# Clearing the expert output in HBM during the recurrence instead of the input projection

### What does this kernel compute?

```python
def hybrid_layer(x, c, ...):
...
    h = rms_norm_2(x, norm1_g) * (1 + sc1) + sh1
    z = h @ w_in
    q, k, v, iq, ik, iw, zr, ga, gr = jnp.split(z, IN_SPLITS, axis=-1)
    hs = lambda t: t.reshape(B, S, N_ATTN_HEADS, ATTN_HEAD_DIM)
    attn = dsa_sparse_attention(hs(q), hs(k), hs(v), iq.reshape(B, S, IDX_HEADS, IDX_DIM), ik, iw, rel_bias)
    rw = rwkv7_branch(zr, tshift_mu, decay_w0, decay_up, iclr_a0, iclr_up, gate_up,
                      k_k, k_a, r_k, lnx_g, lnx_b).astype(x.dtype)
    mixed = jax.nn.sigmoid(ga) * (attn @ w_attn_br) + jax.nn.sigmoid(gr) * (rw @ w_rwkv_br)
    x = x + g1 * (mixed @ w_out)
    h2 = rms_norm_2(x, norm2_g) * (1 + sc2) + sh2
    x = x + g2 * moe_ffn(h2, router_w, router_bias, exp_gate, exp_up, exp_down, sh_gate, sh_up, sh_down)
    return x

def rwkv7_branch(z, ...):
...
    y = wkv7_scan(r, decay, k, v, -kk, kk * a)
```

### What does the change do?

The 18 stores to `expert_out` move from SyncE's program in the input projection to SyncE's program in the second block of the recurrence, ahead of the load of the attention branch weight, and their end is waited for at the end of that block. SyncE's four weight loads in the input projection, which were written out one by one with four stores behind each, become a loop of two turns with two loads each. Nothing that is computed changes.

```diff
--- before.py
+++ after.py
@@ -1162,7 +1162,6 @@
     v_mm, v_out = sig("v2_summed"), sig("v2_out")
     rel_ms, rel_in, toe_mm, toe_sb, toe_dma = sig("relb_set"), K.dma_signal("relb_landed"), sig("toe_summed"), sig("toe_copied"), K.dma_signal("toe_moved")
     K.toe_dma = toe_dma
-    filled = sig("expert_out_filled")
 
     with nc.Block() as block:
         @block.tensor
@@ -1203,25 +1202,19 @@
 
         @block.sync
         def _(sp):
-            parts = [LANE * lane + t for lane in range(UNROLL) for t in range(8, LANE, NT)]
-
-            def fill(count):
-                for _ in range(count):
-                    n = parts.pop(0)
-                    filled.by(sp.dma_start(d["expert_out"][n:n + NT].rearrange("b p n -> p b n"), K.res[:, :, :]), 16)
-
             base = K.ws_issued
-            for n in range(4):
-                sp.wait_ge(summed.sem, 4 * n + 4)
-                K.ws_landed[(base + n) % 2].by(sp.dma_start(K.ws[:, (base + n) % 2, :], d["w_in2"][2 + n]), 16)
-                fill(4)
+            with sp.Fori(0, 2) as i:
+                for s in range(2):
+                    sp.wait_ge(summed.sem, i * 8 + (4 * s + 4))
+                    src = d["w_in2"][bass.ds(i * 2 + (2 + s), 1)].rearrange("a p n -> (a p) n")
+                    sp.dma_start(K.ws[:, (base + s) % 2, :], src).then_inc(K.ws_landed[(base + s) % 2].sem, 16)
+            for s in range(2):
+                K.ws_landed[(base + s) % 2].n += 32
             K.ws_issued += 4
             stream(K, sp, d["w_in2"][6])
-            fill(len(parts))
             stream(K, sp, d["w_v2"])
             for m in range(2):
                 K.gw_in[m].by(sp.dma_start(K.gw[:, m, :], d["w_gate_a"][m]), 16)
-            sp.wait_ge(filled.sem, filled.n)
 
         @block.scalar
         def _(act):
@@ -1529,7 +1522,7 @@
     gsig, g_mm, g_out = s("gate_sigmoid"), s("gate_summed"), s("gate_out")
     cumul, cmin, expd = s("decay_cumulated"), s("decay_before"), s("decay_exps")
     ksq, ss_mm, floored, nrm, made = s("k_squared"), s("k_squares_summed"), s("k_squares_floored"), s("k_norm"), s("chunk_operands")
-    bo_in, bo_mm = s("bonus_in"), s("bonus_summed")
+    bo_in, bo_mm, filled = s("bonus_in"), s("bonus_summed"), s("expert_out_filled")
 
     EARLY_R = 3
 
@@ -1883,7 +1876,10 @@
 
         @block.sync
         def _(sp):
+            for n in [LANE * lane + t for lane in range(UNROLL) for t in range(8, LANE, NT)]:
+                filled.by(sp.dma_start(d["expert_out"][n:n + NT].rearrange("b p n -> p b n"), K.res[:, :, :]), 16)
             K.attn_in.by(sp.dma_start(K.h[:, :, :].rearrange("p k t -> p (k t)"), d["w_attn_br"]), 16)
+            sp.wait_ge(filled.sem, filled.n)
 
         @block.scalar
         def _(act):
```

### What did one profiled run look like?

The page is one execution under the profiler, slowest core; times in us unless marked ns, Lnnn a source line. Parts: engine busy times, 40 slices in busy tenths (PEclk is TensorE's granted clock), DMA queues, the critical chain, the costliest instruction groups (busy, mean ns, idle before and its releaser), DMA issues. The chain is left out here.

```text
span 2496.8 us, 25488 instructions
## 1 busy us (share of the span) xinstructions
PE 2275.4 (91%) x9835; PEld 1130.6 (45%) x9835; DVE 862.4 (35%) x1468; ACT 485.3 (19%) x937; POOL 385.9 (15%) x755
## 2 busy tenths in 40 slices
PE   6998988999998998999967999888879999999985
PEld 3443654443443443444334488535434444444432
DVE  3456843222221130001888533423711111111116
ACT  2013552111110011001235422101011111111111
POOL 0004000400000000000000000000044444444424
PEclk9999999999999998998868999998989999999997
DMA  8502002455424113981202100302089999899867
GB/s 365 208 37 82 29 1 90 154 196 181 146 86 156 47 68 127 382 312 47 76 9 91 63 3 3 135 34 84 1 352 394 413 383 375 335 415 376 360 254 284
DMA packets 68553, 446.42 MB, mean 179 GB/s; under 512 B 12227, under 2 KB 12883, under 8 KB 43505
## 3 DMA queue, kind: packets, MB, share of 16 engines
q0 software_dynamic: 36176, 254.42, 25.8%
q1 hardware_dynamic: 32290, 190.78, 19.8%
HBM read 416.27 MB, written 73.45 MB: 196 GB/s over the span
## 5 line engine op out<-in xcount | busy, mean ns | idle before, releaser
L2533 PE MATMUL psum<-arena 128*64 128x512 f32 (+1 forms) x1088 | 360.6, 595 | 0.8 <-DMA arena<-in_exp_gu,arena 0.8
L938 PE MATMUL psum<-arena 128*128 128x512 f32 x704 | 307.2, 596 | 3.3 <-PEq L870 3.3
L2533 PEld LDWEIGHTS psum<-arena 128*64 128x64 f32 (+1 forms) x1088 | 138.8, 164 | 186.1 <-issue 185.1
L938 PEld LDWEIGHTS psum<-arena 128*128 128x128 f32 x704 | 133.3, 191 | 177.2 <-issue 177.2
L2524 PE MATMUL psum<-arena 128*64 128x512 f32 (+1 forms) x544 | 186.2, 598 | 1.2 <-ACT arena L2566 1.2
L1177 PE MATMUL psum<-arena 128*128 128x512 f32 x384 | 166.9, 597 | 3.6 <-ACTq L1228 3.6
L1068 PE MATMUL psum<-arena 128*128 128x512 f32 x352 | 153.5, 598 | 7.0 <-PEq L157 7.0
L997 DVE SCALAR_TENSOR_TENSOR arena<-psum,arena 128x511 f32<-128x511 f32 x88 | 66.0, 750 | 253.3 <-ACT arena L972 251.7
L2594 DVE TENSOR_TENSOR arena<-arena,psum 128x256 f32<-128x256 f32 x51 | 21.5, 421 | 342.0 <-ACT arena L2562 342.0
L833 PE MATMUL psum<-arena 128*128 128x512 f32 x256 | 113.0, 601 | 8.8 <-DMA arena<-in_w_out 8.1
L2524 PEld LDWEIGHTS psum<-arena 128*64 128x64 f32 (+1 forms) x544 | 68.5, 163 | 113.2 <-issue 111.8
(11 more groups left out here) (508 smaller groups left out, 2956.7 us busy)
## 6 DMA issues: line engine op xcount, KB each, us to landing
scratch_expert_out<-arena SPq DMA_DIRECT2D x18, 2048.0 KB, 18.6
scratch_expert_out<-arena SPq DMA_DIRECT2D x51, 512.0 KB, 9.3
arena<-in_w_ada SPq DMA_DIRECT2D x12, 2048.0 KB, 16.7
arena<-in_ada_w POOLq DMA_DIRECT2D x12, 2048.0 KB, 8.4
arena<-in_w_up SPq DMA_DIRECT2D x22, 1024.0 KB, 4.8
arena<-in_w_in SPq DMA_DIRECT2D x9, 2048.0 KB, 9.1
arena<-in_w_down SPq DMA_DIRECT2D x5, 2048.0 KB, 8.2
arena<-in_w_o SPq DMA_DIRECT2D x2, 2048.0 KB, 8.2
```

Of the source, the lines that this page charges most:

```text
L938: last = pe.matmul(K.bank[2 * (n % 3) + half], w[:, k, P * half:P * half + P], K.h[:, k, :], start=(k == 0), stop=(k == KD - 1))
L2533: last = pe.matmul(K.bank[2 + s][r, :], xt[:, s, P * k + r.start:P * k + r.stop], gu[:, lane, 2 * E_FF * k:2 * E_FF * (k + 1)], start=(k = ...
```

### How fast was the old version?

| | |
|---|---|
| time, median of 3 | 2498.72 us (2494.15 to 2505.74) |
| profiled execution, its own time | 2498.72 us |
| span in the profile | 2496.8 us, 25488 instructions |
| mean granted clock of TensorE | 0.953 |
| PE busy | 2275.4 us (91%) |
| DVE, ACT, POOL busy | 862.4, 485.3, 385.9 us |
| HBM read, written | 416.27 MB, 73.45 MB |

### What happened to the run time?

Slower: a run takes 1.4% more time than it did.

The changed kernel takes 2533.39 us (median of 4, 2529.16 to 2543.45) against 2497.14 us before (median of 4). The ratio, taken over all fast runs, nine of the changed kernel, is 1.0139, 95% interval 1.011 to 1.0167: about 36 us slower.

A forecast was written before the change was run, and what follows sets the result against it. The prediction took PE to set the pace in the input projection and PE's lost issue time to add to the end in the recurrence. 0 gained and 12 to 15 us lost gave 2498.7 + 14 = 2513 us, range 2496 to 2540.

The forecast's parts named there:

- the input projection gains nothing: Input projection: no matmul waits for a weight tile, so taking the 18 stores out gains 0 us.
- the transfers stay hidden: Second block of the recurrence: stores take about 96 us, attention weight lands near 1530 us, 57 us before its reader.
- PE would wait for its instructions: Recurrence: instruction fetch shares DMA engines with the transfers; lost issue time of 12 to 23 us, lower end likelier.
- the sum: Whole kernel: 0 gained in the projection, 12 to 15 us lost in the recurrence, giving 2513 us.
- a stall twice as long beside each transfer: Recurrence: upper case in which PE's issue stall beside each transfer doubles, costing 46 us; no chance of its own given.

### Why was the prediction wrong?

**That the input projection gains nothing was right.** PE did 94 or 95 matmuls in each 40 us there at full clock with the stores beside it and without them. With the stores issued in both stages the kernel took 2535.08 us against 2502.55 us before, the same loss as by the change within the noise, so nothing came back from the projection.

**That the transfers stay hidden was right.** The attention weight, issued behind the stores, was expected about 102 us after the start of the block (1530 us); it landed 103 us after it (1540 us, the block starting 8.7 us later in that execution), 95 us ahead of its reader. From 1536.7 us on the DMA share was down to 0.04, long before PE had finished the block.

**That PE would wait for its instructions was right, and so was the size of the waits, in part by luck.** The forecast scaled the 1.2 us of issue waits beside one 2 MB load to 12 to 23 us and took 12 to 15; 15.6 us were measured, 14.4 us more than before. But they are not 1.2 us for each of 19 transfers: they are eight waits of 0.2 to 3.3 us, each for a block of instructions that came late. The trace shows them: where the code is dense PE stands still every 125 matmuls, and all eight times it goes on 2.2 to 2.5 us after a 16,384-byte packet starts on the DMA queue of kind "instruction". Beside the stores these packets start 7.2 to 8.8 us apart in the first part of the block, which is dense in small matmuls; in the kernel before they start 3.6 to 6.0 us apart there. The Trainium skill, "Runtime: NRT & Kernel Launch", section "Instruction fetch mechanics", says that the sequencer fetches its code through a DMA queue of its own in blocks of 16 KiB, 256 instructions, and that crossing a block is mostly hidden. This trace agrees with the queue and the block (packets of 16,384 bytes, and 250 matmul and weight-load records between two waits) and with "hidden" for the kernel before, 1.2 us in the block; beside continuous stores it was not hidden, 15.6 us.

**The step that failed is the sum: it let a wait of PE cost its own length, and put the clock at nothing without a reason.** "0 gained, 12 to 15 us lost" gave 2513 us; 36 us were measured, and the profile of the block shows 39.3 us, of which 14.4 us are added waits. The missing term, 24.9 us, is the granted clock. After the waits it fell from 1.00 to 0.5, 1.2 GHz instead of 2.4, twice for over 20 us: 113 matmuls in the 20 us from 1476.7 us, with PE busy throughout, and a group of 16 matmuls that took 1.95 us before took 3.62 us. The mean of the block was 0.86; at two levels that is 0.14 x 2 x 198.3 = 55 us at half clock, and work that fills 55 us at half clock would take 28 us at full, so by this estimate up to 28 us are lost, and 24.9 us fit. The size differs between executions: with the stores issued in both stages the same stretch had 12.5 us of added waits and 17.9 us that go with the clock. The measured time does lie inside the stated range of 2496 to 2540 us, but by luck: the only way named above the forecast was a stall twice as long beside each transfer, at 46 us, and nothing in the range was the clock.

**The main cause of the outcome, then: 18 continuous 2 MB stores delay the fetch of PE's instructions in a stage that uses a block every few us; PE stands still for 15.6 us, 14.4 us more than before, and the clock that falls because of it costs 24.9 us more.** That the fall comes from standing still and not from the transfers was shown without any added store: with PE held at six places for 16.6 us in all, the block grew by 32.3 us, with 20 us at a clock of 0.50 and a DMA share of 0.00, and the kernel took 2534.11 us against 2502.55 us. And in the input projection of the kernel before, with the stores beside it at a DMA share of 0.97 and 0.99 and PE without a gap, the clock was 1.00. The Trainium skill, "TensorE: Matmul & The Clock Gate", section "What's actually happening", states that "the default state is throttled, and activity releases the throttle"; this run agrees, 32.3 us lost for 16.6 us of pauses, and so does the stretch of the changed kernel at 0.56 when the stores had ended and the DMA share was 0.04.

**What the stores have to do with the fetch was narrowed, not settled.** It is not the number of stores waiting in the queue: with each store issued only after the last had landed, 7.28 us apart, the kernel took 2540.5 us, and in the dense part of the first chunk one block of instructions came per store. It is not straight code as such: with PE's loop in the projection written out, the stores beside it, the kernel took 2501.38 us, as before; a block lasts some 53 us there, against 159 / 23 = 6.9 us on the mean of the recurrence (23 packets on that queue in its 159 us before). And on the mean it is not the bytes in proportion: half of them, added to the recurrence with gaps between the stores, cost 0.15% as whole stores of 2 MB and 0.27% as stores of 512 KB, against 1.4% for all. Most blocks came in time there, with 1.9 and 1.4 us of issue waits. Whether the gaps did it or the smaller amount was not told apart. Why the blocks start 7.2 to 8.8 us apart beside continuous stores, each of which is some 5.2 us of traffic (2 MB at the 404 GB/s of that stretch), stays open.

### What carries over to other kernels?

Where the choice is free, place bulk transfers beside stages that use few instructions per microsecond (long matmuls, looped or not), not beside dense straight code of small matmuls, even if the DMA share is near nothing there (0.05 here): the instructions of that stage come by DMA too, and were late beside the stores. When a change makes PE wait, look at the granted clock of the stretch after the wait and count both; here the clock cost 24.9 us beside 14.4 us of added waits. A single issue wait that falls together with a single transfer, as the 1.0 us here, is a warning worth scaling up.

### What was unexpected of the hardware?

With half of the stores added to the recurrence in pieces of 512 KB, a wait of PE as short as 1.15 us among small matmuls was followed by some 24 us at half clock in the profiled execution (2510.02 us). Ten executions of that same kernel ran from 2495.29 us at a mean clock of 0.952 to 2520.68 us at 0.944, which suggests that some of them kept the clock there; only the one was profiled. At half clock PE counts as 100% busy (20.00 of 20.00 us), so the busy share rises when the clock falls; only the number of matmuls and the PEclk column tell.
